# Encoder layer on eight cores: the value products of a step move behind all of its projections

**Profile.** How to read it: one execution, slowest core, us unless ns; L and a number is a source line. 1 busy time by engine, 2 the same in 40 slices (tenths; PEclk the granted TensorE clock), 3 DMA queues, 4 the chain that set the end, 5 groups by cost and what they waited for, 6 DMA issues and landing times.

```text
span 2660.5 us, 57768 instructions; the slowest of 8 cores (2632.1 to 2660.5 us)
## 1 busy us (share of the span) xinstructions
PE 2520.3 (95%) x18764; PEld 1349.7 (51%) x19080; DVE 1466.8 (55%) x2799; ACT 1341.9 (50%) x2180; POOL 445.1 (17%) x672
## 2 busy tenths in 40 slices
PE   5766999999999999999999999999999999999997
PEld 1332455564555554555645555545556446556443
DVE  1452454666655556665555566655456665554773
ACT  3351555555555555555555555555555555555442
POOL 0010212111121212121211112121212121111122
PEclk8887999999999999999999999999999999999999
DMA  9798645455554636364555555463636455544444
GB/s 259 170 215 130 204 147 197 155 187 169 173 184 159 211 138 217 138 217 153 197 167 175 171 179 182 160 207 135 230 126 217 152 190 173 179 171 162 160 166 143
DMA packets 90669, 469.70 MB, mean 177 GB/s; under 512 B 10936, under 2 KB 10936, under 8 KB 67792
## 3 DMA queue, kind: packets, MB, share of 16 engines
q1 hardware_dynamic: 53760, 322.84, 36.3%
q0 software_dynamic: 24528, 99.10, 13.6%
q10 hardware_dynamic: 12096, 44.05, 4.8%
HBM read 432.36 MB, written 57.18 MB: 184 GB/s over the span
## 4 chain that ended last, share of the span: by engine, by line
PE 85%; DMA 5%; issue 3%; DVE 3%; ACT 2%; another core or an unknown queue 1%; POOL 0%; SPq 0%; DVEq 0%; ACTq 0%; POOLq 0%
PE MM L519 28%; PE MM L524 13%; PE MM L680 11%; PE MM L690 8%; PE MM L509 6%; PE MM L502 6%; PE S L565 3%; PE OB L600 3%; PE S L572 2%; PE OB L611 2%; DMA wbuf<-bf_QA 1%; ACT PT L806 1%; PE MM L535 1%; PE MM L545 1%; DMA xs<-xe 1%
## 5 line engine op out<-in xcount | busy, mean ns | idle before, releaser
L519 PE MATMUL MM<-hT,wbuf 128*128 128x512 bf16 x3447 | 826.6, 381 | 22.8 <-DMA wbuf<-bf_QA 8.6
L806 ACT ACTIVATE PT<-S 128x1024 bf16<-128x1024 f32 (+1 forms) x560 | 539.3, 963 | 311.1 <-PE S L572 185.8
L784 ACT ACTIVATE th<-MM 128x512 f32<-128x512 f32 x480 | 288.9, 602 | 484.6 <-PE MM L519 340.0
L519 PEld LDWEIGHTS MM<-hT,wbuf 128*128 128x128 bf16 x3584 | 323.6, 98 | 381.6 <-issue 54.9
L524 PE MATMUL MM<-hT,wbuf 128*128 128x256 bf16 x3072 | 367.4, 273 | 1.8 <-ACT hT L759 1.8
L524 PEld LDWEIGHTS MM<-hT,wbuf 128*128 128x128 bf16 x3072 | 288.3, 98 | 53.7 <-issue 18.9
L1117 POOL TENSOR_TENSOR mT<-m 128x512 bf16<-128x512 f32 x160 | 203.4, 1271 | 637.5 <-DVE m L1017 570.0
L680 PE MATMUL MM<-oT,wbuf 128*128 128x512 bf16 x1203 | 296.7, 381 | 7.5 <-issue 3.0
L690 PE MATMUL MM<-wbuf,mT 128*128 128x512 bf16 x1222 | 295.9, 379 | 5.8 <-DVE t L1027 2.1
L843 DVE TENSOR_TENSOR PT<-PT,TS 128x1024 bf16<-128x1024 bf16 x230 | 166.0, 722 | 242.9 <-ACT PT L806 242.7
L1017 DVE SCALAR_TENSOR_TENSOR m<-th,MM 128x512 f32<-128x512 f32 x320 | 214.5, 685 | 105.5 <-PE MM L680 103.0
(11 more groups left out here) (102 smaller groups left out, 2550.6 us busy)
## 6 DMA issues: line engine op xcount, KB each, us to landing
wbuf<-bf_H SPq DMA_DIRECT2D x160, 768.0 KB, 6.0
xs<-xe ACTq DMA_DIRECT2D x84, 512.0 KB, 7.1
xr<-xe POOLq DMA_DIRECT2D x80, 512.0 KB, 5.6
wbuf<-bf_OUT SPq DMA_DIRECT2D x40, 1024.0 KB, 5.8
y<-xr POOLq DMA_DIRECT2D x80, 512.0 KB, 4.0
wbuf<-bf_QA SPq DMA_DIRECT2D x19, 1024.0 KB, 6.8
wbuf<-bf_KA SPq DMA_DIRECT2D x19, 1024.0 KB, 6.0
wbuf<-bf_VA SPq DMA_DIRECT2D x19, 1024.0 KB, 6.0
```

The costliest lines, as they stand in the source:

```text
L519: m = e.matmul(bank[:, :], lhsT=w[:, kc, c0:c0 + 128], rhs=hT[:, kc, o:o + 512], start=(kc == 0), stop=(kc == 7))
L784: e.activation(out=th[:, i % 2, :], in_=bank[:, :], func=AF.Tanh, scale=0.5).then_inc(s_th, 1)
L806: e.activation(out=pt, in_=sc, func=AF.Exp).then_inc(s_exp, 1)
```

**Old kernel.**

| | us |
|---|---|
| median of 3 runs | 2672.95 |
| lowest, highest | 2663.5, 3041.84 |
| the profiled execution, its own time | 2662.01 |
| its span, slowest core (core 0) | 2660.5 |
| spans of the other cores | 2632.1 to 2653.3 |

**Task.**

```python
h = rms_norm(x, g_pre) * (1 + scale) + shift
proj = jnp.einsum('bsd,de->bse', h, w_in)
qa, ka, va, za, qb, kb, vb, zb, ga, gb = jnp.split(proj, cuts, axis=-1)
oa = neighbourhood_attention(qa, ka, va, na_rpb) * jax.nn.silu(za)      # 8 heads of 64, window 8 x 16 on a grid
ob = sliding_window_attention(qb, kb, vb, sw_sink) * jax.nn.silu(zb)    # 8 heads, 2 key heads, |t - s| <= 128
merged = (jax.nn.sigmoid(ga) * jnp.einsum('bse,ed->bsd', oa, w_pa)
          + jax.nn.sigmoid(gb) * jnp.einsum('bse,ed->bsd', ob, w_pb))
y = jnp.einsum('bsd,de->bse', merged, w_out)
return x + gate * rms_norm(y, g_post)
```

**Patch.** The half-way point is gone. All projections that a step owes are put ahead of the values of two steps back, and the values, the division and the turn stand at the end of the step, directly in front of the next step's scores.

```diff
--- before.py
+++ after.py
@@ -160,8 +160,7 @@
             lagging.append(s)
             order += norms.get(si, [])
             goal = total * (si + 1) / len(st)
-            half = (done + goal) / 2
-            while fills and done + weight(fills[0]) / 2 < half and ready(fills[0], si):
+            while fills and done + weight(fills[0]) / 2 < goal and ready(fills[0], si):
                 done += weight(fills[0])
                 order.append(fills.pop(0))
             if len(lagging) > LAG:
@@ -169,9 +168,6 @@
             for w in turns:
                 w[0] -= 1
             turns_go()
-            while fills and done + weight(fills[0]) / 2 < goal and ready(fills[0], si):
-                done += weight(fills[0])
-                order.append(fills.pop(0))
         order += fills
     last = h_items(n_tb - 1)
     for i in range(LAG):
```

**After the run.** The kernel needs nearly the same time, 0.4% more.

The changed kernel takes 2668.74 us, median of 22 runs, beside 2659.12 for the kernel before, median of 22; the ratio is 1.004, with a 95% interval of 1.002 to 1.0059. That lies inside the stated range of 2640 to 2700 and inside 2%, but it is a loss of about 10 us that is clear of the interval, where +2 us was forecast. The profiled execution took 2683.95 us. Some executions of any of these kernels are disturbed and a good deal longer; the comparisons leave them out.

The account below looks back on a forecast made before the run. TensorE, busy 95% of the span, was taken to bound the kernel by its instructions' time. Terms 0 + 5 - 3 + 0 = +2 us on the profiled 2662.0 gave 2664 us, range 2640 to 2700.

Parts of the forecast that it names:

- The boundaries: TensorE's switches between matmul kinds in 535 steps: scores' entry cost moves behind the values and stays, 0 (bounds -52 to +556).
- Banks and moved waits: Steady steps: fills waiting for a free bank, and the moved values and divisions, stay hidden with over 1 us to spare.
- rivals of banks: Rows of projections in blocks 1 to 18 run out of banks: +65 us, 2727 us, chance 0.05.
- of feeding: Twelve small matmuls in a row, values and scores, are not fed fast enough: +107 us, 2769 us, chance 0.02.
- The T items: Steps holding T0, T1, Z, T2, where ScalarE is behind: 0.2 us in 14 blocks, 0.65 in 4, +5 us.
- "res": A block's last residual sum moves ahead of the next block's first scores: 1.0 us less wait, two or three times, -3 us.
- It lands when it did: Within the residual-sum term: the xr load is issued at an item that does not move, so its landing is unchanged.
- The first 240 us: Start of the kernel: anything won goes into the 8.57 and 14.40 us waits for weights, 0.
- On the other queues little moves: ScalarE and, but for the residual sum, GpSimd keep item order; SyncE's weight loads are released by the same projections.
- the prediction's fourth rival: TensorE's idle time from 300 to 2590 us goes, all 32 us: 2630 us, chance 0.05.

Follow-up runs that it names:

- Experiments 1: The changed order in blocks 1 to 19 only, the first block in the old order, against the kernel before: 2649.16 us, ratio 0.9975.
- 2: The changed order in the first block only, blocks 1 to 19 in the old order, against the kernel before: 2672.9 us, ratio 1.0057.
- 3: The whole change, with GpSimd's ten weight casts held until the twelfth exponential, against the kernel before: 2655.67 us, ratio 0.9984.
- 5: The kernel before with only its ten casts moved earlier, behind the first block's third normalisation: 2678.0 us (three runs), ratio 1.0116 to the kernel before.

**Why the prediction was wrong.**

- **The boundaries: right.** Values to scores 0.35 us and projection to projection 0.216, so the entry of the scores neither vanished nor grew. That was the term with the widest bounds (-52 to +556), and the earlier trace rows had settled it.
- **Banks and moved waits: right.** No new wait in most steps. The rivals of banks and of feeding did not occur.
- **The T items: right mechanism, wrong size.** Forecast 0.65 us in each of four blocks and 0.2 in fourteen, +5. Measured about 0.5 in each of the four, partly the longer wait for hT and partly sz, and nothing in the fourteen: +2. The 0.2 had been taken from a margin worked out as "just free", and it was free.
- **"res": right in what it gave, wrong in part of the way.** The wait at the start of a block for oabS is gone on core 0, as forecast, about -2 us by the waits; the blocks 1 to 18 of that core became 3.5 us shorter in all. But VectorE's wait for xr did not grow everywhere: from 51.8 to 4.0 us on core 0 and from 45.4 to 13.3 on core 3, unchanged on core 1, and from 20.4 to 26.7 on core 7 (each 300 to 2580 us). "It lands when it did" was an assumption; the landing varies by several microseconds from core to core.
- **"The first 240 us ... 0": this is the step that failed**, and with it "On the other queues little moves". Its term was 0, and some +10 us stand in its place. I had seen that the first block would become faster and that this would go into the waits of the earlier trace rows. I took those waits as fixed points, transfers that land when they land. They are not: ten casts are issued by an engine that walks the item list in step with the others, so a faster first block issues them sooner, and the transfers that TensorE waits for, and those that stand ahead of these on SyncE's queue, share the DMA engines with them. I had compared the order of the items on GpSimd's and SyncE's queues and not their times. What is won there does get lost, but not by being absorbed: the waits grow by more. Experiments 1 and 2 place the loss there, 3 takes it away by moving the casts back 0.8 us, 5 makes it without the change. The gain of 1.5 us in steps turned into some 10 us in the slowest core. Against the own time of the profiled execution, 2662.0, the forecast was +2 us; against the median of the runs shown, 2672.95, its 2664 read as a gain of 0.3%, and the kernel became 0.4% slower. Even where the sign agrees, the cause forecast for it is not the one found.
- **The reading of the earlier trace rows was weaker than it looked.** Busy time is counted from records, some of which are missing on core 0: its 2258.0 of 2290 us come from 17300 matmuls, while core 7 of the same kernel, with 17567, shows 2282.75. So some 7 us were idle and not 32, which made the idle time a smaller prize than the prediction's fourth rival had it. The waits called "issue" of 0.2 us appear on core 0 and core 6 of both kernels, the two with fewer matmul records, and not on the six others; they are holes in the record. And the view of waits names eleven kinds on core 0 where the prediction says nine; the two left out are of 0.3 and 0.2 us.

**What to carry to other kernels.**

When an edit makes a stretch faster that is later stopped by a transfer, the gain isn't simply absorbed: list every DMA issue that rides on the faster engines, and ask what each of them will now collide with. A transfer is exposed not only while it moves but as long as it stands behind others on its own queue. In a stretch in which the DMA engines are full, an early issue of something that nobody needs yet is a cost to whatever is needed first; compare times of issue, not only orders of queues. And where the time is that of the slowest of several cores, read the start of the steady part on each core before looking for the cause inside it.

**What the hardware showed that was not expected.**

- A reload issued 10 us ahead of the casts, but still behind two other loads on its queue, took 71.6 us against 19.9, where the casts themselves took 42.4 and 41.6.
- Two queues with work shared the DMA engines by packets and not by bytes: 280 and 283 packets in 50 us, but 4.60 and 1.86 MB.
- The result hangs on a small lead: with 16 us and more block 1 started at 226 to 251 us, with under 11 at 252 to 288.
